# Odd layer's gates: two passes of 256 columns joined into one matmul of 512, in four groups of 256 features

**Profile.** How to read it: one execution, slowest core, us unless ns; L and a number is a source line. 1 busy time by engine, 2 the same in 40 slices (tenths; PEclk the granted TensorE clock), 3 DMA queues, 4 the chain that set the end, 5 groups by cost and what they waited for, 6 DMA issues and landing times.

```text
span 258.0 us, 4462 instructions
## 1 busy us (share of the span) xinstructions
PE 250.2 (97%) x1658; PEld 224.5 (87%) x1658; DVE 197.6 (77%) x411; ACT 158.2 (61%) x301; POOL 25.5 (10%) x53
## 2 busy tenths in 40 slices
PE   7999999999999999999999999999999999999991
PEld 6889998899878788887888999999989999987880
DVE  2978999998997899748668708399897879872754
ACT  5868794787428863746376737458778666660231
POOL 3007140001010000010200000030003000100021
PEclk9999999999999999999999999999999999999999
DMA  7999979450444566545547960816254341010004
GB/s 232 391 395 335 316 248 330 159 165 0 163 165 156 187 239 234 174 151 166 167 158 243 336 237 3 290 43 207 113 168 163 115 155 58 31 53 0 4 1 163
DMA packets 22453, 44.59 MB, mean 173 GB/s; under 512 B 1056, under 2 KB 1568, under 8 KB 22432
## 3 DMA queue, kind: packets, MB, share of 16 engines
q1 hardware_dynamic: 21424, 42.60, 48.4%
q10 hardware_dynamic: 864, 1.19, 1.3%
q0 software_dynamic: 144, 0.52, 0.5%
HBM read 43.26 MB, written 1.05 MB: 172 GB/s over the span
## 4 chain that ended last, share of the span: by engine, by line
PE 85%; DVE 6%; issue 2%; POOL 1%; DMA 1%; ACT 1%; POOLq 0%; DVEq 0%; ACTq 0%
PE products L1095 12%; PE products L1099 12%; PE products L1097 12%; PE products L1136 11%; PE products L1137 11%; PE products L1139 11%; PE turned L1025 3%; PE products L1117 3%; PE attended L1180 3%; DVE w_lo L816 2%; PE products L1128 1%; DMA hn<-in_x_turned 1%; PE scores L1157 1%; PE scores L1159 1%; PE scores L1158 1%
## 5 line engine op out<-in xcount | busy, mean ns | idle before, releaser
L816 DVE TENSOR_TENSOR w_lo<-w_raw,w_hi 128x1024 fp32r<-128x1024 f32 x74 | 88.9, 1225 | 6.9 <-ACT w_hi L668 6.1
L668 ACT CAST w_hi<-w_raw 128x1024 fp32r<-128x1024 f32 x74 | 75.6, 1047 | 24.5 <-PE products L1099 9.2
L1095 PE MATMUL products<-hnT_hi,w_hi 128*128 128x256 f32 x288 | 82.4, 286 | 0.0
L1099 PE MATMUL products<-hnT_hi,w_lo 128*128 128x256 f32 x288 | 81.5, 283 | 0.0
L1097 PE MATMUL products<-hnT_lo,w_hi 128*128 128x256 f32 x288 | 81.5, 283 | 0.0
L1095 PEld LDWEIGHTS products<-hnT_hi,w_hi 128*128 128x128 f32 x288 | 55.2, 192 | 0.6 <-DVE w_lo L816 0.4
L1097 PEld LDWEIGHTS products<-hnT_lo,w_hi 128*128 128x128 f32 x288 | 55.2, 192 | 0.0
L1099 PEld LDWEIGHTS products<-hnT_hi,w_lo 128*128 128x128 f32 x288 | 55.2, 192 | 0.0
L724 ACT ACTIVATE probs<-probs,least 128x128 f32<-128x128 f32 (+1 forms) x48 | 21.4, 447 | 23.2 <-DVE least L965 23.2
L1136 PE MATMUL products<-w_hi,hnT_hi 128*128 128x512 f32 x80 | 31.9, 399 | 0.1
L1137 PE MATMUL products<-w_hi,hnT_lo 128*128 128x512 f32 x80 | 31.2, 390 | 0.0
(11 more groups left out here) (176 smaller groups left out, 348.3 us busy)
## 6 DMA issues: line engine op xcount, KB each, us to landing
w_raw<-in_c_w_in SPq DMA_DIRECT2D x16, 1024.0 KB, 5.4
w_raw<-in_ab_w_in SPq DMA_DIRECT2D x12, 1024.0 KB, 5.3
w_raw<-in_ab_w_out SPq DMA_DIRECT2D x4, 1024.0 KB, 5.0
w_raw<-in_c_w_out SPq DMA_DIRECT2D x4, 1024.0 KB, 5.1
w_raw<-in_ab_w_in SPq DMA_DIRECT2D x4, 256.0 KB, 4.4
w_raw<-in_ab_w_in SPq DMA_DIRECT2D x2, 512.0 KB, 7.5
h<-in_x SPq DMA_DIRECT2D x2, 512.0 KB, 11.2
out<-hn SPq DMA_DIRECT2D x2, 320.0 KB, 2.6
```

Source lines behind the costliest of these rows:

```text
L668: nc.scalar.copy(w_hi[:, n % SPLIT_SLOTS, :, :], w_raw[:, half % RAW_SLOTS, part, :]).then_inc(hi_ready, 1)
L816: nc.vector.tensor_tensor(w_lo[:, n % SPLIT_SLOTS, :, :], w_raw[:, half % RAW_SLOTS, part, :], w_hi[:, n % SPLIT_SLOTS, :, :].bitcast(fp32 ...
L1095: nc.tensor.matmul(to, wh, hi[:, chunk, :], start=begins and c % 2 == 0, stop=False, skip_group_check=True)
L1099: last = nc.tensor.matmul(to, wl, hi[:, chunk, :], start=False, stop=ends, skip_group_check=True)
```

**Timings so far.**

| what | value |
|---|---|
| time, median of 3 runs | 260.38 us (260.25 to 260.43) |
| the profiled execution: time, span | 259.79 us, 258.0 us |
| TensorE busy | 250.2 us (97%), 1658 matmuls |
| VectorE busy | 197.6 us (77%), 411 instructions |
| ScalarE busy | 158.2 us (61%), 301 instructions |
| granted TensorE clock | 0.998 of full speed |
| matmuls of 256 columns, L1095, L1097, L1099 | 288 each; 192 of all of them are the odd gates |
| chain of work that ended last | TensorE 85%, VectorE 6% |

**Task.**

```python
def odd_layer(hn, w_in, w_out):
    z = hn @ w_in                                  # (256, 1024) @ (1024, 4096)
    q, k, v, g = jnp.split(z, [C_WIDTH, 2 * C_WIDTH, 3 * C_WIDTH], axis=-1)
    y = dilated_mixture(q.reshape(hs), k.reshape(hs), v.reshape(hs)).reshape(Bn, S, C_WIDTH)
    return (y * jax.nn.silu(g)) @ w_out            # 16 heads of 64; g has 1024 features
```

**Change tried.** The high and low parts of x become the two halves of one tensor `hnT`. For the odd gates one matmul with the high weights moves both halves, 512 columns, into a whole bank, and a second of 256 columns adds the low weights times the high part into the first half. The second half of the bank then has to be added to the first: ScalarE copies it into `tanh`, and VectorE adds bank and copy into `gate`. The gates are made in four groups of 256 features instead of two of 512, and their weights are loaded as 256 columns of all 1024 rows. The places of heads and of other steps in the list change as well.

```diff
-    for c in range(2):
-        whole("odd_in", 3 * D + c * BLOCK, "gate_turned", c)
+    for place in range(4):
+        groups.append(("gate_merged", place))
+        halves.append(("odd_in", 0, 3 * D + place * SEQ))
+        items.extend((len(groups) - 1, len(halves) - 1, q, None) for q in range(2))
...
+    for g in range(15, 19):
+        at(2 * first_item[g] + 4 + GATE_SUM, ("gate_sum", g))
+        at(2 * first_item[g] + 4 + GATE_END, ("gate_end", g))
...
-        hnT_hi = sb("hnT_hi", [P, CHUNKS, SEQ], fp32r)
-        hnT_lo = sb("hnT_lo", [P, CHUNKS, SEQ], fp32r)
+        hnT = sb("hnT", [P, 2, CHUNKS, SEQ], fp32r)
...
+            elif GROUPS_OF_BANKS[group][0] == "gate_merged":
+                engine.wait_ge(gate_summed, GROUPS_OF_BANKS[group][1] + 1)
...
+                if n in ALL_CHUNKS_HALVES:
+                    rows = matrices[matrix][:, column:column + SEQ].rearrange("(k p) c -> p k c", p=P)
+                    place = w_raw[:, n % RAW_SLOTS].rearrange("p k (a c) -> p (k a) c", c=SEQ)
+                    sp.dma_start(place, rows).then_inc(w_loaded[n % RAW_SLOTS], 16)
+                    continue
...
+                    elif kind == "gate_merged":
+                        act.wait_ge(dve_emptied, dve_emptied_before(n))
+                        if place >= 2:
+                            act.wait_ge(gate_done, place - 1)
+                        for c, bank in enumerate(pair(n)):
+                            last = nc.scalar.copy(tanh[:, place % 2, c * SEQ:(c + 1) * SEQ], bank[:, SEQ:BLOCK])
+                        last.then_inc(rest_copied, 1)
+                elif what == "gate_end":
+                    place = GROUPS_OF_BANKS[n][1]
+                    act.wait_ge(gate_summed, place + 1)
+                    nc.scalar.activation(tanh[:, place % 2, :], gate[:, place // 2, place % 2, :], ACT.Tanh,
+                                         scale=0.5).then_inc(merged_tanh, 1)
...
+                elif what == "gate_sum":
+                    place = GROUPS_OF_BANKS[n][1]
+                    dve.wait_ge(rest_copied, place + 1)
+                    for c, bank in enumerate(pair(n)):
+                        cols = slice(c * SEQ, (c + 1) * SEQ)
+                        last = nc.vector.tensor_tensor(gate[:, place // 2, place % 2, cols], bank[:, 0:SEQ],
+                                                       tanh[:, place % 2, cols], ALU.add)
+                    last.then_inc(gate_summed, 1)
+                elif what == "gate_end":
+                    place = GROUPS_OF_BANKS[n][1]
+                    dve.wait_ge(merged_tanh, place + 1)
+                    part = gate[:, place // 2, place % 2, :]
+                    nc.vector.scalar_tensor_tensor(out=part, in0=tanh[:, place % 2, :], scalar=1.0, in1=part,
+                                                   op0=ALU.add, op1=ALU.mult).then_inc(gate_done, 1)
...
+                    if kind == "gate_merged":
+                        for r in range(2):
+                            chunk = 4 * quarter + 2 * half_item + r
+                            for c, bank in enumerate(pair(group)):
+                                cols = slice(r * SEQ + c * P, r * SEQ + (c + 1) * P)
+                                nc.tensor.matmul(bank[:].rearrange("p (a b) -> p a b", b=SEQ),
+                                                 w_hi[:, slot, half_item, cols], hnT[:, :, chunk, :],
+                                                 start=chunk == 0, stop=False, skip_group_check=True)
+                                last = nc.tensor.matmul(bank[:, 0:SEQ], w_lo[:, slot, half_item, cols],
+                                                        hnT_hi[:, chunk, :], start=False,
+                                                        stop=chunk == CHUNKS - 1, skip_group_check=True)
...
 HEADS_AT = (
     ((18, 24),
-     (6, 8, 10, 13, 18, 19, 21, 23),
-     (5, 5, 6, 11, 13, 13, 18, 21),
-     (4, 4, 5, 10, 10, 11, 12, 19)),
-    ((14, 21),
-     (6, 9, 11, 13, 14, 15, 17, 19),
-     (4, 7, 7, 8, 13, 14, 15, 15),
-     (3, 4, 5, 6, 11, 13, 13, 14)),
+     (6, 9, 11, 13, 18, 19, 21, 23),
+     (5, 5, 8, 11, 13, 14, 18, 19),
+     (4, 4, 5, 10, 10, 12, 12, 18)),
+    ((14, 20),
+     (6, 9, 11, 13, 14, 15, 16, 19),
+     (4, 7, 7, 7, 13, 14, 15, 15),
+     (3, 3, 5, 5, 11, 13, 13, 14)),
     ((15, 26),
-     (6, 7, 9, 12, 15, 17, 21, 24),
-     (5, 5, 7, 9, 12, 12, 15, 21),
-     (3, 4, 6, 6, 10, 10, 12, 18)),
+     (6, 9, 10, 12, 15, 16, 20, 24),
+     (5, 5, 7, 7, 11, 11, 13, 19),
+     (3, 3, 4, 6, 10, 10, 12, 16)),
 )
 EVEN_AT = (
...
-    (21, ("mix", 0)), (21, ("mix", 1)), (23, ("gelu_inner", 5)), (25, ("gating", 0)), (24, ("gelu_outer", 5)),
-    (26, ("y_pair", 0)), (28, ("mix_u", 0)), (27, ("y_pair", 1)), (33, ("mix_u", 1)), (38, ("gating", 1)),
+    (20, ("mix", 0)), (23, ("mix", 1)), (23, ("gelu_inner", 5)), (24, ("gating", 0)), (24, ("gelu_outer", 5)),
+    (25, ("y_pair", 0)), (32, ("mix_u", 0)), (27, ("y_pair", 1)), (25, ("mix_u", 1)), (41, ("gating", 1)),
```

More of the change, by code:

```diff
@@ L43 @@
 SOON, AHEAD, RATE, MOST_TURNS, LAG = 4, 13, 2.0, 5.0, 2
-LAST_ROUND = {2: 6, 3: 7, 4: 13, 5: 10, 6: 6, 7: 9, 8: 9, 9: 12, 10: 11, 11: 17, 12: 19, 13: 19, 14: 20, 15: 16, 16: 20, 17: 22,
-              18: 24, 19: 23, 20: 25, 21: 21, 22: 28, 23: 29}
+LAST_ROUND = {2: 6, 3: 7, 4: 13, 5: 10, 6: 6, 7: 9, 8: 9, 9: 12, 10: 11, 11: 17, 12: 19, 13: 19, 14: 20,
+              15: 16, 16: 20, 17: 22, 18: 24, 19: 23, 20: 25, 21: 21, 22: 28, 23: 29}
 LAGS = {4: 0, 5: 2, 6: 4, 7: 0, 8: 2, 9: 5, 10: 7, 11: 1, 12: 4, 13: 10, 14: 4, 15: 1}
@@ L50 @@
     ((18, 24),
[7 rows of a table removed]
[7 rows of a table added]
     ((15, 26),
[3 rows of a table removed]
[3 rows of a table added]
 )
 EVEN_AT = (
-    (6, ("gelu_inner", 3)), (8, ("gelu_outer", 3)), (11, ("layer_norm", 0)), (17, ("layer_norm", 1)),
-    (21, ("mix", 0)), (21, ("mix", 1)), (23, ("gelu_inner", 5)), (25, ("gating", 0)), (24, ("gelu_outer", 5)),
-    (26, ("y_pair", 0)), (28, ("mix_u", 0)), (27, ("y_pair", 1)), (33, ("mix_u", 1)), (38, ("gating", 1)),
-    (45, ("y_pair", 2)), (46, ("y_pair", 3)),
+    (6, ("gelu_inner", 3)), (8, ("gelu_outer", 3)), (11, ("layer_norm", 0)), (18, ("layer_norm", 1)),
+    (20, ("mix", 0)), (23, ("mix", 1)), (23, ("gelu_inner", 5)), (24, ("gating", 0)), (24, ("gelu_outer", 5)),
+    (25, ("y_pair", 0)), (32, ("mix_u", 0)), (27, ("y_pair", 1)), (25, ("mix_u", 1)), (41, ("gating", 1)),
+    (45, ("y_pair", 2)), (47, ("y_pair", 3)),
 )
@@ L79 @@
 )
+GATE_SUM, GATE_END = 2, 3
 ROWS_AT, WINDOWS_AT = (3, -1)
@@ L143 @@
 GMLP_PAIRS = (2, 3)
+ALL_CHUNKS_HALVES = {item[1] for item in ITEMS if GROUPS_OF_BANKS[item[0]][0] == "gate_merged"}
+LAST_OUTPUT = GROUPS_OF_BANKS.index(("gate_merged", 3)) + 1
 VALUE_KINDS = ("value", "value_tile")
@@ L186, in steps @@
     for place, step in ODD_AT:
-        at(2 * first_item[16] + place, step)
+        at(2 * first_item[17] + place, step)
+    for g in range(15, 19):
+        at(2 * first_item[g] + 4 + GATE_SUM, ("gate_sum", g))
+        at(2 * first_item[g] + 4 + GATE_END, ("gate_end", g))
     end = 2 * len(ITEMS)
@@ L305, in build @@
         ones = v[:, 0, 0:P]
+        hnT_hi, hnT_lo = hnT[:, 0, :, :], hnT[:, 1, :, :]
         half = half_rstd[:, 0:1]
@@ L379, in build @@
         probs_scaled = sem("probs_scaled")
+        rest_copied, gate_summed = sem("rest_copied"), sem("gate_summed")
+        merged_tanh, gate_done = sem("merged_tanh"), sem("gate_done")
         y_turned, y_hi, y_lo = sem("y_turned"), sem("y_hi"), sem("y_lo")
@@ L944, in _ @@
                             dve.wait_ge(attended, {0: EVEN_HEADS, 2: EVEN_HEADS + 8, 3: N_HEADS}[n] // BATCH)
-                            dve.wait_ge(dve_emptied, dve_emptied_before({0: 4, 2: 15, 3: 16}[n]) + 1)
+                            if n == 0:
+                                dve.wait_ge(dve_emptied, dve_emptied_before(4) + 1)
+                            else:
+                                dve.wait_ge(gate_done, 2 * n - 2)
                             part = y[:, t, BLOCK:D] if n == 0 else y[:, c, t * BLOCK:(t + 1) * BLOCK]
@@ L986, in _ @@
                     layer, t, c = n // TILES, n % TILES, step[2]
-                    group = (7, 17)[layer] + t
+                    group = (7, LAST_OUTPUT)[layer] + t
                     if n == 3:
@@ L1087, in _ @@
                         continue
-                    if kind in ("query", "key", "gate_turned"):
+                    if kind == "gate_merged":
[9 more added lines that the diff above has]
+                                                        stop=chunk == CHUNKS - 1, skip_group_check=True)
+                    elif kind in ("query", "key", "gate_turned"):
                         for c in range(4):
```

**Predicted.** The prediction took TensorE to bound the kernel while the odd gates are made. About 0.45 us saved by the merge, with added work beside the path and moved steps counted as nothing, gave 259.8 us, range 258.6 to 261.0 us.

**Outcome.** The kernel now needs 0.64% less time.

The changed kernel takes 258.62 us (median of 6 runs, 258.21 to 258.86) against 260.24 us for the kernel before: a ratio of 0.9936, with a 95% interval of 0.9924 to 0.9948, so 1.3 to 2.0 us less. The profiled execution has a span of 256.9 us; that of the kernel before had 258.0 us.

The account below looks back on a forecast made before the run.

Parts of the forecast that it names:

- The merge saves 0.45 us: Odd gates on TensorE: joining two 256-column passes into one of 512 saves about 0.007 us, 64 times, about 0.45 us.
- The moved heads and steps: Places of heads and steps in the list: can give or cost some tenths, unpriced by any row, counted as nothing.
- TensorE bounds the kernel: Odd gates: TensorE is busy all 5.00 us of both stretches, so the change is worth what leaves its sequence, less waits.
- The additions on VectorE: Odd gates: eight additions, about 2.7 us more on VectorE, lie beside the path as long as they are in time.
- the way to the other side: Full stretches: four additions delay VectorE's weight roundings by 4 x 0.34 us, TensorE waits, about 261.3 us; slower by over 0.2%: 0.23.
- A bank is needed again about 6 us after its group's end: Odd gates' PSUM banks: needed one group later, about 6 us, with the sum placed halfway, so a small wait or none.

**Why the prediction was right about the gates and wrong about the size.**

The forecast was 259.8 us, faster by 0.6 us, with a range of 258.6 to 261.0 us; the kernel got faster by 1.6 us, to 258.62 us. That this lies just inside the range is luck, as most of the gain came from a term that the forecast had put at nothing. **The main cause of the gain is the new order of steps in the even layer, which holds no merged gate: with those places alone, and all gates as before, the kernel took 259.04 us against 260.16 us (ratio 0.9963, 0.9950 to 0.9976).** The merged gates give about 0.4 us by the traces, and only because the odd heads' steps were moved with them. The times agree (258.95 us with the new places alone, 258.62 us with the merged gates as well), but the intervals of these two overlap.

- *The merge saves 0.45 us, since 512 columns take nearly twice the time of 256.* Right in mechanism and nearly in size, though two slips stand in the sum: its rows, rounded to 0.01 us, give 0.01 us a pair and 0.64 us in all, and 260.38 us less 0.45 us is 259.9 us and not 259.8 us. In the traces a pair of 512 and 256 columns takes 0.352 us and three matmuls of 256 columns take 0.36 us. Between kernels that differ in the gates alone, the time from the first odd query to the output is shorter by 0.38 us with all places new (84.53 and 84.15 us) and by 0.36 us with the odd places new (84.52 and 84.16 us). The Trainium skill, page "TensorE: Matmul & The Clock Gate", section "Wait — 56ns, not 53.3ns?", has back-to-back matmuls at full clock start N / 2.4 GHz plus about 2.5 ns apart; by that figure the join would have been worth an estimated 64 x 2.5 ns = 0.16 us. The trace does not agree: it has 0.12 us between starts for 256 columns and 0.23 us for 512, which is 13 to 20 ns over N / 2.4 GHz, and the measurement decides.
- *The moved heads and steps give or cost some tenths; no row prices them, and they count as nothing.* This is the step that failed. Their term is about -1.1 us: with the new places and the old gates the kernel took 258.95 us (ratio 0.9956, 0.9944 to 0.9968). In the kernel before, TensorE waited 0.28 us and 0.59 us around 77 us, for the division of one even head and the mask of the next, the last one, both of which VectorE had behind a layer norm. After the change it waits for neither, and that stage is shorter by 0.80 us. Rows that show what there was to win were to be had: the page's chain gave VectorE 6% of the span on a kernel whose TensorE is 97% busy, and the list of waits named this mixing, with 0.3 us. The forecast read rows of the gates and of the output projection alone.
- *TensorE bounds the kernel, so the change is worth what it takes from TensorE's sequence, less any wait.* Right for the gates, too narrow for the kernel: what paid was waits of TensorE in a stage that the forecast never looked at.
- *The additions on VectorE, about 2.7 us, stay beside the path.* The size was right: VectorE is busy for 2.6 us more. That they stay beside the path holds only with the new places. With the merged gates at the old places the kernel took 261.30 us, slower than before (ratio 1.0048, 1.0036 to 1.0060): TensorE waited 1.35 us at the start of the output projection for two things that VectorE had not yet made, low weights (ready at 227.90 us) and then the third group's sum (ready at 228.57 us, with TensorE starting at 228.67 us). That is the way to the other side that the forecast named, VectorE without room, but that its 261.3 us was met so closely is luck: it had four sums push back weights by 1.4 us, and in the trace two sums and 1.8 us of idling for a tanh (1.0 us before the change) stood ahead, and a third sum ended the wait. With the odd heads moved as well the kernel took 259.56 us (ratio 0.9969, 0.9951 to 0.9988), and those weights were begun 3.4 us before they were needed.
- *A bank is needed again about 6 us after its group's end, its sum is placed halfway, and so brings a small wait or none.* Right for the whole change, which shows no such wait, but not with half of the time to spare: the first three sums end 0.7, 1.4 and 1.5 us before their banks are needed. With the merged gates at the old places it failed, as said: there the third sum ended the wait of 1.35 us.
- *The odd places by themselves.* With them alone the kernel took 259.91 us against 260.16 us (ratio 0.9998, 0.9981 to 1.0016), which does not show a gain. In the trace they took one head's scores and a transpose out of the output stage (0.72 us less) and put them into the gates' stage (0.42 us more). Their use is to have VectorE make the weights and the sums in time.

What orders all this is that VectorE takes its steps one by one in the list's order: in the kernel before the mask of the last even head started at 76.43 us, after the layer norm that VectorE began at 72.27 us, although TensorE had begun that head's scores at 73.11 us. The Trainium skill, page "TensorE: Matmul & The Clock Gate", section "Architectural detail: the array is 16× 32×32, not 1× 128×128", calls the queues of VectorE and ScalarE strict first in, first out; the trace agrees for VectorE with these starts. When only the mask was moved ahead (with the mixing cut in two), the kernel took 260.55 us (ratio 1.0015, 0.9999 to 1.0032), no gain: TensorE then waited 0.96 us for the same head's division, which still stood behind 3.49 us of subtractions for low weights. With all even places new the division stands ahead of them, and the 0.77 us that this kernel gains in the stage are gained between 71 and 82 us; which of its places suffice was not tried.

The parts add up: 0.9963 for the even places times 0.9969 for the merge with the odd places is 0.9932, and the whole change measured 0.9936.

**What to carry to other kernels.**

A change that also moves steps is two changes, and the moved steps have to be priced from the whole span: where another engine than the bound one holds some per cent of the chain that ended last, an order of steps can win or lose there, far from the edited lines. The share is a pointer and not the price: VectorE's 6% of the span are 15 us, and the waits found there were 0.87 us. Moving work between two stages in which the bound engine has no gaps gained nothing here that the times show; moving it ahead of a busy engine's long steps is worth the wait that stands behind it, and the whole dependent chain has to move, or the wait comes back at the next link. Work added to an engine that is busy in nearly all of a stretch (4.94 of 5 us here) can cost what it pushes back, so it has to be placed together with what it would push. Where an instruction waits for two things, the one that the view names need not be the one that came last: here the weights named were ready 0.77 us before TensorE went on, and the sum 0.10 us before.

**What the runs showed of the hardware.**

A matmul's start-to-start time has a small part beside the columns: at a granted clock of 0.998 of 2.4 GHz, 256 columns take 0.12 us and 512 take 0.23 us, while 256 / 2.4 GHz is 0.107 us and 512 / 2.4 GHz is 0.213 us. With a weight load for each matmul that part is 13 to 20 ns, so fewer and wider matmuls saved 2% of the gates' time and no more.

Three transposes hold TensorE for 0.33 us, though the distance to the next start shows only 0.25 us: the matmul behind them starts early, and the one after that follows after 0.20 us instead of 0.12 us (256 columns) or 0.31 us instead of 0.23 us (512 columns). These 0.08 us are the rest of the transposes and no cost of turning from them to products: 0.25 and 0.20 us make 0.45 us, as three transposes at their pace of 0.11 us and one matmul at 0.12 us do. It is so at nearly each such turn in all traces. One in the odd keys of the kernel before, by the timeline of TensorE and then by the chain that ended last, which goes by ends:

```profile
194.28 0.49 PE L1025 MATMUL turned<-ident,probs 128*128 128x128 f32 x3
194.53 0.36 PE L1095 MATMUL products<-hnT_hi,w_hi 128*128 128x256 f32 x1
194.73 0.28 PE L1097 MATMUL products<-hnT_lo,w_hi 128*128 128x256 f32 x1
194.85 0.28 PE L1099 MATMUL products<-hnT_hi,w_lo 128*128 128x256 f32 x1
...
194.32 0.12 PE products L1099
194.44 0.33 PE turned L1025 x3
194.77 0.12 PE products L1095
194.89 0.12 PE products L1097
```
